# Delta rule on eight cores: crossed and straight 64x64 products sent in turn, one cyclic order of steps per engine

**Trace summary.** One profiled execution on the slowest core, in us unless ns is written; L12 is line 12 of the kernel. 1 busy time (PEld: TensorE's weight loads), 2 busy tenths in 40 slices (PEclk: granted clock), 3 DMA queues, 4 the chain that ended last, 5 costly groups with the idle time before them and its releaser, 6 DMA issues. The chain is left out here.

```text
span 1199.6 us, 33742 instructions; the slowest of 8 cores (1188.2 to 1199.6 us)
## 1 busy us (share of the span) xinstructions
PE 1069.3 (89%) x14354; PEld 1025.5 (85%) x14354; DVE 774.0 (65%) x1544; ACT 546.8 (46%) x1121; POOL 364.4 (30%) x524
## 2 busy tenths in 40 slices
PE   5899799999998376988899998998987899999996
PEld 5899799999987266888888888888986899999996
DVE  5677867844558825766676766775664578886553
ACT  5243333235633245555655566555443444444352
POOL 0002589801964003232232232433132023331000
PEclk9899899999998687999999999999999899999998
DMA  7725552645533610121200100111000635556631
GB/s 200 217 72 121 146 167 85 139 135 149 120 94 73 152 48 2 42 72 44 70 23 22 43 22 24 34 34 34 19 3 13 235 134 182 186 174 195 194 108 37
DMA packets 124966, 115.84 MB, mean 97 GB/s; under 512 B 30464, under 2 KB 111488, under 8 KB 124800
## 3 DMA queue, kind: packets, MB, share of 16 engines
q1 hardware_dynamic: 124816, 113.68, 33.3%
HBM read 95.77 MB, written 16.71 MB: 94 GB/s over the span
## 5 line engine op out<-in xcount | busy, mean ns | idle before, releaser
L1015 PE MATMUL in_pp<-in_x_hi,in_w_hi 128*128 128x416 f32 (+1 forms) x352 | 132.6, 377 | 29.5 <-DVE in_w_lo L815 29.5
L1016 PE MATMUL in_pp<-in_x_lo,in_w_hi 128*128 128x416 f32 (+1 forms) x352 | 126.0, 358 | 0.0
L1017 PE MATMUL in_pp<-in_x_hi,in_w_lo 128*128 128x416 f32 (+1 forms) x352 | 125.9, 358 | 0.0
L2201 PE MATMUL rw_ring<-rw_XD,rw_Dpt 64*64 64x128 f32 (+1 forms) x1584 | 94.5, 257 | 20.4 <-DVE rw_XD L1922 18.3
L2062 ACT COPY rw_XD<-rw_ring 128x256 f32<-128x256 f32 x132 | 48.8, 369 | 124.2 <-PE rw_ring L2201 120.7
L2201 PEld LDWEIGHTS rw_ring<-rw_XD,rw_Dpt 64*64 64x64 f32 x1584 | 75.8, 134 | 29.1 <-DVE rw_XD L1922 16.3
L1015 PEld LDWEIGHTS in_pp<-in_x_hi,in_w_hi 128*128 128x128 f32 x352 | 69.1, 196 | 34.2 <-DVE in_w_lo L815 20.9
L1894 DVE STREAM_TRANSPOSE rw_Dpt<-rw_XD 128x256 f32<-128x256 f32 x99 | 43.8, 443 | 77.7 <-ACT rw_XD L2062 77.7
L742 ACT ACTIVATE home_zo<-in_zrow,in_rest 128x416 f32<-128x416 f32 (+1 forms) x50 | 31.8, 636 | 135.8 <-issue 82.1
L815 DVE TENSOR_TENSOR in_w_lo<-home_raw,in_w_hi 128x1024 fp32r<-128x1024 f32 x38 | 55.1, 1450 | 48.4 <-ACT in_w_hi L709 47.8
L1376 PE MATMUL tail_bank<-tail_xn_hi,tail_w_hi 128*128 128x264 f32 (+1 forms) x272 | 78.8, 290 | 0.0
(11 more groups left out here) (442 smaller groups left out, 3201.4 us busy)
## 6 DMA issues: line engine op xcount, KB each, us to landing
home_raw<-in_w_in SPq DMA_DIRECT2D x38, 512.0 KB, 5.0
early_raw<-in_w_gate SPq DMA_DIRECT2D x15, 512.0 KB, 3.8
early_raw<-in_w_val SPq DMA_DIRECT2D x15, 512.0 KB, 3.4
scratch_zr<-home_zo SPq DMA_DIRECT2D x36, 208.0 KB, 2.6
home_raw<-in_w_down SPq DMA_DIRECT2D x8, 512.0 KB, 3.6
early_raw<-in_w_down SPq DMA_DIRECT2D x8, 512.0 KB, 4.0
home_raw<-scratch_zr SPq DMA_DIRECT2D x7, 576.0 KB, 5.1
home_raw<-in_w_gate SPq DMA_DIRECT2D x7, 512.0 KB, 3.7
```

The costliest lines, as they stand in the source:

```text
L1015: pe.matmul(out, wh[:, k, :], of_slot(xh, x, k), start=(k == 0), stop=False)
L1016: pe.matmul(out, wh[:, k, :], of_slot(xl, x, k), start=False, stop=False)
L1017: mm = pe.matmul(out, wl[:, k, :], of_slot(xh, x, k), start=False, stop=(k == KD - 1))
L2201: last = pe.matmul(out[h, j, :], l[h, j], by, start=alone or (opens and n == 0 and j == 0), stop=alone or (closes and n == len(terms) - 1 ...
```

**Starting point.**

- time, median of 3 runs (lowest, highest): 1200.5 us (1197.67, 1203.48)
- profiled execution, span of the slowest core (core 6): 1199.6 us
- spans of the eight cores: 1188.2 to 1199.6 us
- mean granted TensorE clock of the cores: 0.962 to 0.972
- TensorE matmul busy: 1069.3 us (89%)
- VectorE busy: 774.0 us (65%)
- ScalarE busy: 546.8 us (46%)
- GpSimd busy: 364.4 us (30%)
- instructions: 33742
- first and last matmul of the delta rule's chunks (line 2201): from about 458 us to about 921 us

**Reference program.**

```python
def step(S, inp):                       # per head: state S is 64 x 64, [value, key]
    r_t, w_t, k_t, v_t, kk_t, a_t = inp
    sa = jnp.einsum('bhvk,bhk->bhv', S, -kk_t)
    S = (S * w_t[:, :, None, :] + sa[..., None] * (kk_t * a_t)[:, :, None, :]
         + v_t[..., None] * k_t[:, :, None, :])
    return S, jnp.einsum('bhvk,bhk->bhv', S, r_t)
s_last, y = lax.scan(step, s0, (tm(r4), tm(w4), tm(k4), tm(v4), tm(kk), tm(a4)))
```

**Patch.** Every engine of the delta rule gets one cyclic order of steps, written as a string. A word is a step, or several joined by `|`; `.a` and `.b` name the chunk, and each `-` or `+` shifts the step to the turn before or after. The strings are walked with an index that runs over the turns, and semaphore values are counted from the same walk. On TensorE the steps joined by `|` are sent together: their matmuls alternate by the columns already sent. The products in `CROSSED` write the other head's partitions of the bank. What is computed, and how often, stays as it was.

```diff
-PE_HALF = [("AabT Z32 RH+ X32 AakT D2 RH AqbT Z64 Vt X64t D4 U w D8 S X4 Y+ Y AqkT centred ss squares").split(),
-           ("AabT Z32 RH+ X32 AakT D2 RH AqbT Z64 kinv X64t D4 U Vt D8 S X4 spread Y+ Y bonus AqkT g").split()]
-DVE_HALF = ["Dt D O X32 Xt32 AakT AqbT Dt2 X64t Dt4 X2 hat_b Dt8 X3 L Sadd X4 Xt S AqkT sg".split(),
-            "Dt D O X32 Xt32 inv AakT AqbT Dt2 kkn X64t Dt4 X2 b Dt8 X3 hat_b y_inv Sadd X4 Xt S y_scale y_bonus y_gate bonus AqkT".split()]
-ACT_HALF = ["Z32 Bt D2 RH Z64 Kt th D4 U Vt wt D8 kk2 at Y decays e y_centre nrm y_root".split(),
-            "Z32 Bt D2 RH Z64 Kt D4 U Vt D8 Y bb g".split()]
+PE_TURN = ("AqbT.b-|D2.b-|S.b-- ss X4.a-|Vt.b- AqkT.b-|D4.b- squares-- AqbT.a-|Z32.a- RHv.a- kinv X32.a-|RH.a- D8.b-|AqkT.a- bonus Z64.a- spread-- "
+           "X64t.a- X4.b-|Yv.a-|AakT.b- U.a- Z32.b-|AabT.a|Vt.a Y.a- g S.a-|X32.b-|RHv.b- D2.a w+ a+ Z64.b-|RH.b- D4.a|AakT.a X64t.b- Yv.b-|AabT.b U.b- "
+           "D8.a|Y.b- centred- ")
+DVE_TURN = ("y_bonus- y_gate- bonus+ Dt.a+ D.a+ O.a+ Sadd.a X32.b S.a Dt2.a+ Xt32.b hat_b.b+ AakT.a+ X64t.b X2.a+ Dt4.a+ Dt.b+ D.b+ O.b+ ld++ L++ X3.a+ "
+            "sg++ Dt8.a+ AqbT.b+ Dt2.b+ Sadd.b AqkT.b+ X4.a+ nmax++ inv++ S.b Xt.a+ X2.b+ Dt4.b+ AqbT.a+ kkn++ X32.a+ y_inv b++ Xt32.a+ Dt8.b+ X3.b+ "
+            "hat_b.a++ AqkT.a+ X64t.a+ X4.b+ y_scale AakT.b+ Xt.b+ ")
+ACT_TURN = ("Y.b- D8.a y_centre- Bt.b D2.b nrm+ D4.b decays Vt.b Z32.a y_root- e2+ e3+ RH.a D8.b Z64.a th++ U.a Kt.b Z32.b kk2++ Y.a bb g+ Vt.a+ Bt.a+ "
+            "D2.a+ Z64.b RH.b sx++ D4.a+ wt++ Kt.a+ U.b at++ ")
+POOL_TURN = ("kT.b-- kp- rk- aT.a- X.a- kT.a- aT.b- rT.a- X.b- rT.b- t ")
+
+CROSSED = ["AabT", "AakT", "AqbT", "AqkT", "Vt", "RH", "S", "Y"]
+WIDE = ["AabT", "AakT", "D4", "D8"]
+TWO_TERMS = ["S", "Y"]
...
+def walk(order):
+    for i in range(FIRST - 2, NB + 3):
+        for group in order:
+            steps = [(name, i + shift, q) for name, q, shift in group if runs(name, i + shift, q)]
+            if steps:
+                yield steps
...
+def in_turn(products):
+    left, sent = [n for n, _ in products], [c for _, c in products]
+    while any(left):
+        i = min((i for i in range(len(left)) if left[i]), key=lambda i: sent[i])
+        left[i] -= 1
+        sent[i] += products[i][1]
+        yield i
...
-                            for h in HALF:
+                            for i, h in enumerate(HALF):
                                 by = masks[h, ID] if r is None else r[h, j]
-                                last = pe.matmul(out[h, j, :], l[h, j], by, start=alone or (opens and n == 0 and j == 0),
+                                last = pe.matmul(out[HALF[1 - i] if crossed else h, j, :], l[h, j], by, start=alone or (opens and n == 0 and j == 0),
                                                  stop=alone or (closes and n == len(terms) - 1 and j == HP - 1))
...
+                def together(steps):
+                    products = [of_ring(*step) for step in steps]
+                    for x in products:
+                        next(x)
+                    for i in in_turn([size_of(name) for name, _, _ in steps]):
+                        next(products[i])
+                    for x in products:
+                        next(x, None)
+
+                for steps in walk(ORDER["pe"]):
+                    name, t, q = steps[0]
+                    if q is not None:
+                        together(steps)
+                    elif name in FINISH:
+                        finish(name, t)
                     else:
...
+                        prepare(name, t)
```

More of the change, by code:

```diff
@@ L1473 @@
[L1473 to L1485, removed]
@@ new lines, with parsed, is_full, exists @@
+FIRST, SAMPLES = 0, NB
+def parsed(order):
+    groups = []
+    for word in order.split():
+        group = []
+        for step in word.split("|"):
+            name, _, chunk = step.rstrip("+-").partition(".")
+            group.append((name, {"": None, "a": 0, "b": 1}[chunk], step.count("+") - step.count("-")))
+        groups.append(group)
+    return groups
+def is_full(t):
+    return t >= FULL
+def exists(t, q):
+    return FIRST <= t < NB or (t == SAMPLES and not q)
+def runs(name, t, q):
+    if name in FINISH:
+        return FULL <= t <= SAMPLES
+    return exists(t, q) and (is_full(t) or name not in STATE_ONLY)
@@ new lines, in size_of, with counted @@
+def size_of(name):
+    return (2 if name in TWO_TERMS else 1) * HP * len(HALF), 2 * C if name in WIDE else C
+def counted(order, signal):
+    reached, value = {}, {}
+    for steps in walk(order):
+        sent = list(in_turn([size_of(name) for name, _, _ in steps]))
+        for i in sorted(range(len(steps)), key=lambda i: len(sent) - sent[::-1].index(i)):
+            name, t, q = steps[i]
+            by = signal(name), q
+            reached[by] = reached.get(by, 0) + 1
+            value[name, t, q] = reached[by]
+    return value
@@ L1607, in schedule, with signal, waits_of, until @@
[L1607 to L1615, removed]
+            return t == SAMPLES
+        def signal(engine, name, q):
+            if name == "decays":
+                return kept
+            return PREP[engine] if q is None else SEM[engine][SIGNAL[engine](name)][q]
+        def waits_of(eng):
+            had = {}
+            def until(sem, value):
+                if had.get(sem.name, 0) < value:
+                    had[sem.name] = value
+                    eng.wait_ge(sem, value)
+            def after(engine, name, t, q=None):
+                if (name, t, q) in VALUE[engine]:
+                    until(signal(engine, name, q), VALUE[engine][name, t, q])
+            return until, after
@@ L1664, in chunk_before, with result @@
             return (t, 0) if q else (t - 1, 1)
[L1666 to L1692, removed]
+        USES = [(OPENING.get(name, name), t, q) for steps in walk(ORDER["pe"]) for name, t, q in steps if q is not None and name not in OPENING.values()]
+        TURN_OF = {use: i for i, use in enumerate(USES)}
+        SIDE_USES = [[(name, t) for steps in walk(ORDER["pe"]) for name, t, q in steps if q is None and i in SIDES[name]] for i in range(len(side))]
+        def result(t, q, name):
+            n = size_of(name)[1]
+            return ring[:, TURN_OF[name, t, q] % NBANK, 0:HP * n].rearrange("p (j c) -> p j c", c=n)
         with nc.Block() as block:
@@ L1697, in _ @@
                 src = scratch["zr"].rearrange("z p t -> p z t")
+                until, after = waits_of(sp)
                 def load(t):
[L1701 to L1709, removed]
+                    after("pe", "a", t - 2)
+                    for name in ("th", "sx", "kk2"):
+                        after("act", name, t - 2)
+                    for name in ("kkn", "bonus"):
+                        after("dve", name, t - 2)
+                    for name in ("kp", "rk"):
+                        after("pool", name, t - 2)
+                    for q in range(Q):
+                        after("pe", "Vt", t - 2, q)
+                        after("pool", "rT", t - 2, q)
                     first, last = (0, ZT) if is_full(t) else (4, ZT - 1)
@@ L1733, in _ @@
             def _(pool):
+                until, after = waits_of(pool)
                 pool.memset(geps[:], GN_EPS).then_inc(zero, 1)
@@ L1773, in keys @@
+                def keys(name, s):
                     W = width(s)
                     k, kp, a, t = zv(s, 4, 4), *(v3(B[n], W) for n in ("kp", "a", "t"))
-                    pool.wait_ge(prep_act, at(s, PREP_ACT, "at"))
-                    if is_full(s - 1):
-                        pool.wait_ge(prep_pe, at(s - 1, PREP_PE, "bonus"))
-                    for j in range(HP):
-                        last = pool.tensor_scalar(t[:, j], a[:, j], kah[:, j:j + 1], ka1[:, j:j + 1], ALU.mult, ALU.add)
@@ L1781, in keys @@
-                    alone(last, prep_pool)
-                    wait_z(pool, s)
-                    alone(pool.tensor_tensor(kp, k, v3(B["t"], W), ALU.mult), prep_pool)
-                    if is_full(s):
-                        alone(pool.tensor_tensor(v3(B["rk"], W), zv(s, 0, 4), kp, ALU.mult), prep_pool)
+                    if name == "t":
+                        after("act", "at", s)
+                        after("pe", "bonus", s - 1)
+                        for j in range(HP):
+                            last = pool.tensor_scalar(t[:, j], a[:, j], kah[:, j:j + 1], ka1[:, j:j + 1], ALU.mult, ALU.add)
+                        last.then_inc(prep_pool, 1)
+                    elif name == "kp":
+                        until(*z_loads(s))
+                        pool.tensor_tensor(kp, k, v3(B["t"], W), ALU.mult).then_inc(prep_pool, 1)
+                    else:
+                        pool.tensor_tensor(v3(B["rk"], W), zv(s, 0, 4), kp, ALU.mult).then_inc(prep_pool, 1)
@@ L1788, in first_inverse @@
+                    after("pool", name, s)
                 def first_inverse(t, q):
                     m = M[q]
```

(228 more changed lines are left out.)

729 lines of the change are left out of this document (251 added, 478 removed).

**Forecast.** TensorE was taken to bound the delta rule. Overlap saves 4.2 us a turn, 54 us over 13 turns and 69 us with the last 3.5; two thirds kept, 46 us, gives 1154 us, range 1122 to 1192.

**After the run.** Faster: a run takes 7.3% less time than it did.

| | before | after |
|---|---|---|
| time, median of five runs each (lowest, highest) | 1203.48 us (1197.67, 1233.48) | 1110.49 us (1109.80, 1123.35) |
| ratio | | 0.927, 95% interval 0.922 to 0.932: faster |
| span of the profiled execution | 1199.6 us (core 6) | 1121.6 us (core 5) |
| S products of the delta rule on core 1, first to last start | 480.2 to 917.0 us | 479.1 to 826.4 us |

The forecast was 1154 us with a range of 1122 to 1192.

A forecast was written before the change was run, and what follows sets the result against it.

The forecast's parts named there:

- TensorE bounds the stage: Delta rule's chunk loop, some 440 of 1200 us: TensorE busy 36.48 and 36.02 of 40 us, ahead of VectorE and ScalarE.
- what the products cost: TensorE: 0.47 us per 64-column product, 0.87 per 128; 40 units, 18.6 us, in a turn without outputs, plus 2.9 us preparation.
- crossed and straight products overlap: TensorE groups: if four quadrants work at once, a group costs only its larger side; full overlap was called open.
- The fear that weight loads go one after another at 29 ns: Rival on TensorE: 64-column pairs gain nothing, only wide ones, some 1.8 us a turn; 1170 us or so.
- The count: TensorE's groups in a turn without outputs hold 31 units, 9 fewer than 40, saving 4.2 us a turn.
- The 46 us kept of the overlap: Delta rule: two thirds of the 69 us that full overlap would save were expected to reach the end.
- The reason it gave for a loss: TensorE at 17.3 us and VectorE at 17.2 us a turn stand at once; groups start with their later input; longer fill and drain.
- the sum: Whole kernel: 69 us of overlap in the delta rule, two thirds kept, 46 us, giving 1154 us.
- The change removes no product: Delta rule on TensorE: the same products remain; crossed ones go to idle quadrants, in turn with straight ones.
- inputs tied in pairs: With crossed products gaining nothing, new orders with tied inputs add 0.7 us a turn, 12 us: 1212 us; chance of slower 0.09.
- a longer fill and drain: Delta rule: a pipeline of three turns fills and drains longer, one reason not all 69 us arrive; no separate size given.
- The turns with outputs: Last 3.5 turns of the delta rule: 4.2 us saved in each, included in the 69 us.

**Why the gain was twice the forecast: the new orders, counted as a cost, give half of it.**

The gain, 92 us against the 1202.1 us of before, has two causes of about equal size. The new orders of steps give 47 us by themselves: with all products straight (each writes the partitions of its own head) and no groups, the kernel took 1155.5 us against 1202.1. The crossing with its groups gives the other 45 us: from 1155.5 to 1110.5 us.

**That TensorE bounds the stage, and what the products cost, was right with a gap.** It was busy 90% of a turn, but before the change 2.7 us of the 25.4 us turn were idle, in five waits. The forecast's own terms, 18.6 us of products and 2.9 of preparation, left 3.9 us of the turn unfilled; it saw the busy share and took the rest for something that stays.

**That crossed and straight products overlap was right, and in full.** In the trace after, two products of 64 columns take 0.49 us together where one alone took 0.47. The fear that weight loads go one after another at 29 ns falls: 32 loads and matmuls fit into 0.49 us, 15 ns each. The Trainium skill (TensorEngine Tiling (Array Packing), The Solution) names four independent tiles for 64x64; the trace agrees, with that 0.49 us.

**The count was off by one.** In units of one 64-column product, 0.465 us, the forecast put a turn's groups at 31 of 40. Each group costs its larger side, and in the group of S (crossed, 2 units), X32 and RHv (both straight, 1 each) either side is 2, so it is 30: up to 4.65 us a turn instead of 4.2.

**The 46 us kept of the overlap came out, but by two misses that cancelled.** Measured from the new orders alone the crossing with its groups gives 45 us: a turn without outputs went from 23.16 to 20.49 us, 2.7 us, and the last four turns from 114.0 to 99.7 us, 3.6 us each. The forecast took two thirds of 69 us. By the groups of the kernel full overlap would be 10 units in each of 12 turns and 17 in each of 4, an estimate of 87 us, and 45 us is only half of that: more was on offer than it counted, and less of it was kept. It expected TensorE to need 17.3 us a turn and VectorE, by the lower of its two windows, 17.2; on core 1 they were busy 18.2 and 17.4 us of a turn of 20.5. The reason it gave for a loss is borne out in part: idle time of TensorE rose from 1.4 to 2.3 us a turn, and VectorE's busy time, scaled to 40 us of the turns without outputs on core 1, from 30.3 to 33.9 us. TensorE's wait for one transpose of VectorE's doubled, from 6.3 us in ten turns with the new orders alone to 12.7 (us in total, times, longest):

```profile
PE rw_ring L2186 <- DVE rw_Dpt L1896: 12.7, 11, 1.5
```

**The step that failed is the sum: it had no term for the orders.** "The change removes no product" was true, and the forecast then let the new orders appear only as losses: inputs tied in pairs, a longer fill and drain. By themselves they took the turn without outputs from 25.42 to 23.16 us and the last four turns from 133.5 to 114.0 us, 27 + 20 = 47 us. With that term the sum would have given 46 + 47 = 93 us. TensorE's waits in ten turns fell from 24.2 to 13.5 us, and its busy time for the same products by 1.0 us a turn (22.7 to 21.8). Some 0.6 us of that is an estimate from the waits too: three of five are gone, and one of them held TensorE up for 0.2 us more than its idle time. The feared losses were partly real: with all products straight, putting back the groups, that is joint waits and sending in turn, cost 28 us (1155.5 to 1183.2). With the crossing, joint waits without sending in turn cost nothing that shows (1120.6 without groups, 1120.5 in one execution with them). The longer fill and drain can't be seen: the first S product came 1.1 us sooner than before, and the last one stood 10.3 and 10.4 us behind the last decay copy, before and after.

**The turns with outputs were undersized, for the same reason.** The forecast gave each 4.2 us before its cut to two thirds, and the whole change gave 8.5: 4.9 from the orders, 3.6 from the crossing and its groups.

The two halves also need each other. With the old orders and the crossing alone the kernel took 1184.2 us, 18 us less than before: TensorE's busy time fell by 3.2 us a turn, but 2.3 us of it returned as waits for VectorE and ScalarE. On the new orders the same crossing without groups gave 35 us (1155.5 to 1120.6), and alternating within groups 10 us more (1110.5). One wait taken out of the old order by itself brought nothing: moving one product behind its neighbour removed a wait of 0.64 us a turn, which had held TensorE up for 0.85 us in all, the next wait for the same engine, ScalarE, grew by those 0.85 us, and the time stayed at 1202.4 us (ratio 1.001, 0.999 to 1.002).

What stays open is which of the moves in the new orders bring the 47 us. The traces show a block of some 4 us of preparation on ScalarE ahead of a copy that the chain of products needs, in the old order; that spreading this block over the turn is the main part of it is argued from the timeline and was not tried alone. Whether the joint waits or the sending in turn cost the straight products 28 us, and whether VectorE, busy 33.9 of 40 us, now limits the turn, was not tried either.

**What to carry to other kernels.**

Where a change rewrites the order of in-order engines along with the thing it is named for, price the order by itself: list the critical engine's waits in one period, and ask of each which engine's queue makes it, before treating them as fixed. Work taken off a busy engine pays only as far as the chain through the others leaves room, so halving products and loosening the chain belong together: here 18 us and 47 us alone, 82 us as a pair. Products of 64x64 blocks whose layout may be chosen should alternate between keeping and swapping the partition halves; here 35 of 45 us came from that, before any interleaving within products.

**What the runs showed of the hardware that was not expected.**

Four 64x64 blocks of the array ran f32 matmuls at once with next to no loss: 15 ns from start to start (32 in 0.49 us), a weight load for each included, against 29 ns with two blocks (16 in 0.47 us).

With products sent whole, matmuls of the next product, on the other blocks, started before the last six of the product ahead. The Trainium skill (TensorE: Matmul & The Clock Gate, Part 3, The mechanism) says that matmuls start and end strictly in the order sent; in the starts of this trace they do not: the first matmul of the later product stands at 602.51 us, the last of the earlier one at 602.68 us. That seams of unlike products save time is seen in the whole too: 1120.6 us without any groups, against 1155.5 us with the same order and all products straight.
